# Near steps of a hybrid encoder layer: SyncE's transposes reordered, the first convolution unit in the score banks, the last products with v a slot later

## The edit

For steps t >= 15:

- the six convolution units use the pairs (1, 3, 0, 3, 0, 3) of half banks instead of (0, 3) in turn; pair 1 lies in the score banks of even heads. The first unit waits until VectorE has read the scores that were there, and the first of the last four score products waits for that unit's eviction. Those four products come behind three and five units instead of two and four.
- the products with v of groups 6 and 7 of the tile before are in slots 4 and 5 instead of 3 and 4.
- SyncE issues the two `hT` transposes for step t + 2 at slots 10 and 12 instead of both at slot 13, the x loads for t + 3 behind `Bt` instead of ahead of it, `Wt` at slot 3 instead of 1 and the store that reads it at slot 9 instead of 7.

```diff
@@ -296,7 +296,7 @@
         if 1 <= t <= NS:
             for b in corder(t - 1):
                 ORD[t - 1, "c%d" % b] = len(ORD)
-                ws = (1, 2, 0) if t < NF - 1 else (0, 3)
+                ws = (1, 2, 0) if t < NF - 1 else (1, 3, 0, 3, 0, 3)
                 w = ws[corder(t - 1).index(b) % len(ws)]
                 CV[t - 1, "c%d" % b] = w, sum(v[0] == w for v in CV.values())
 
@@ -362,7 +362,7 @@
         return out + [n * m + k for k, at in (last if t == NS else now).items() if at == s]
 
     def pvslot(t, s):
-        return listed(t, s, 8, {4: 0, 5: 1, 6: 3, 7: 4}, {0: 7, 1: 8, 2: 10, 3: 11},
+        return listed(t, s, 8, {4: 0, 5: 1, 6: 4, 7: 5}, {0: 7, 1: 8, 2: 10, 3: 11},
                       {0: 8, 1: 10, 2: 12, 3: 14, 4: 16, 5: 17, 6: 18, 7: 19})
 
     def ptslot(t, s):
@@ -526,11 +526,11 @@
                 sp_weight(k)
             for s in range(nslots(t) + 1):
                 J = t - 1 - NF
-                if 0 <= J < NF and s == 1:
+                if 0 <= J < NF and s == 3:
                     sp.wait_ge(s_wp, 4 * (J + 1))
                     sp.wait_ge(s_cst, 16 * J)
                     sp.dma_start_transpose(out=Wt[:], in_=flat(Wp[:])).then_inc(s_wT, 16)
-                if 0 <= J < NF and s == 7:
+                if 0 <= J < NF and s == 9:
                     i0 = tile_of(t - 1, 0)
                     sp.wait_ge(s_wT, 16 * (J + 1))
                     sp.dma_start(out=cs_d[i0:i0 + 2].rearrange("u p d s -> p u d s"),
@@ -550,10 +550,11 @@
                         n = 2 * (cc - NF) + 1 - u
                         sp.wait_ge(s_Sc, n + 1)
                         sp.dma_start(out=S_d[tile_of(cc, u)], in_=Sbf[n % 2][:]).then_inc(s_Sd[n % 2], 16)
-                if s == (6 if t < NF - 1 else 13) and t + 2 < NS:
+                if s == (6 if t < NF - 1 else 10) and t + 2 < NS:
                     sp_hT(t + 2, 0)
+                if s == (6 if t < NF - 1 else 12) and t + 2 < NS:
                     sp_hT(t + 2, 1)
-                if s == (7 if t < NF - 1 else 13) and t + 3 < NS:
+                if t < NF - 1 and s == 7:
                     sp_x(t + 3)
                 if t == NS:
                     if s == 2:
@@ -571,6 +572,8 @@
                     sp_wstore(k)
             if 1 <= t < NS:
                 sp_Bt(t - 1)
+            if t >= NF - 1 and t + 3 < NS:
+                sp_x(t + 3)
             if t == NS - 1:
                 for n in range(10):
                     sp_early(n)
@@ -625,7 +628,10 @@
             for s, n in punits(c + 1)[-2:]:
                 pe.wait_ge(*freed(c + 1, n))
         elif w == 1:
-            pe.wait_ge(s_XX, max(0, 2 * c))
+            if c + 1 < NS:
+                pe.wait_ge(s_XX, max(0, 2 * c))
+            if att(c + 1):
+                pe.wait_ge(s_nm, 2 * (16 * (c - NF) + (11 if c + 1 < NS else -1)))
         elif w == 2:
             pe.wait_ge(s_Sa, max(0, nst(c - 1) + 2 if c >= 1 else 0))
         else:
@@ -723,8 +729,10 @@
         t = NS - 1 - i // 2
         if q == 0:
             pe.wait_ge(s_Sa, 2 * (NF - 1))
-            for w in (1, 2):
-                pe.wait_ge(s_cf2[w], convs_on(NS - 1, w))
+            pe.wait_ge(s_cf2[2], convs_on(NS - 1, 2))
+        if q % 16 in (0, 12):
+            m = q // 16 + NF + 1
+            pe.wait_ge(s_cf2[1], convs_on(NS - 1 if m == NS else m - 1 if q % 16 == 12 else m - 2, 1))
         if j == 0:
             for tt in near(i):
                 pe.wait_ge(*freed(tt, "k"))
@@ -775,8 +783,8 @@
             qs = qconv(t)
             for k, b in enumerate(corder(t - 1)):
                 pe_conv(t - 1, b)
-                if k in (1, 3):
-                    for q in qs[k - 1:k + 1]:
+                if k in (2, 4):
+                    for q in qs[k - 2:k]:
                         pe_qk(q)
 
     def pe_far_step(t):
```

## The program it belongs to

```python
h = rms_norm(x, norm_in_g)
proj = jnp.einsum('bsd,de->bse', h, w_in)
z, xbc, dt_raw, q, k, v, ga = jnp.split(proj, PROJ_SPLITS, axis=-1)
xbc = lax.conv_general_dilated(xbc, conv_w.reshape(D_CONV, 1, CONV_CH), ...)
xbc = jax.nn.silu(xbc + conv_b)
...
y_fwd = ssd_chunked(xh, dt_f, A_f, Bm, Cm)
y_bwd = rev(ssd_chunked(rev(xh), rev(dt_b), A_b, rev(Bm), rev(Cm)))
...
# windowed_gqa, for each block of 128 queries and its 384 keys
logits = jnp.einsum('bqkgd,btkd->bkgqt', qb, kb) * scale + bias
m = jnp.maximum(jnp.max(logits, axis=-1, keepdims=True), s)
p = jnp.exp(logits - m)
denom = jnp.sum(p, axis=-1, keepdims=True) + jnp.exp(s - m)
o = jnp.einsum('bkgqt,btkd->bqkgd', p, vb)
...
return x + jnp.einsum('bse,ed->bsd', cat, w_out)
```

## The kernel as it stood

| what | value |
| --- | --- |
| time, three runs | 1794.96 us median, 1760.77 to 1852.54 |
| the profiled execution | 1762.54 us |
| its span, slowest core (others from 1746.6) | 1761.4 us |
| mean granted TensorE clock, slowest core | 0.955 |
| TensorE busy | 1493.1 us, 85% |
| VectorE busy | 1224.2 us, 70% |
| ScalarE busy | 1171.6 us, 67% |
| GpSimd busy | 663.7 us, 38% |
| DMA queue q1 | 313.22 MB, 75.5% of 16 engines' span |
| SyncE's queue around one step's start | two `hT` 3.44 us, two `xf` 2.08 us, `Wt` 1.48 us |
| last `P` of the first `pT` of that step written | 780.36 us |

### One profiled run, no edit

The page is one execution under the profiler, slowest core; times in us unless marked ns, Lnnn a source line. Parts: engine busy times, 40 slices in busy tenths (PEclk is TensorE's granted clock), DMA queues, the critical chain, the costliest instruction groups (busy, mean ns, idle before and its releaser), DMA issues.

```text
span 1761.4 us, 53243 instructions; the slowest of 8 cores (1746.6 to 1761.4 us)
## 1 busy us (share of the span) xinstructions
PE 1493.1 (85%) x15728; PEld 1014.5 (58%) x15728; DVE 1224.2 (70%) x2959; ACT 1171.6 (67%) x2634; POOL 663.7 (38%) x839
## 2 busy tenths in 40 slices
PE   1699889898888888888888885699999999999995
PEld 0577677776667666666766763344444444444442
DVE  2476755467677676677666766587888788888883
ACT  5576666467777777777776765366666666666663
POOL 2010100012222222212221213367777777777774
PEclk9899999999999999899999996899999999999997
DMA  8799994248789789888777779866767677667863
GB/s 228 226 209 276 281 273 114 58 95 183 180 180 184 175 179 177 171 173 160 167 165 158 173 157 251 248 155 162 183 182 175 161 184 186 170 175 175 187 159 94
DMA packets 488916, 316.62 MB, mean 180 GB/s; under 512 B 417696, under 2 KB 424192, under 8 KB 487936
## 3 DMA queue, kind: packets, MB, share of 16 engines
q1 hardware_dynamic: 488640, 313.22, 75.5%
HBM read 139.60 MB, written 72.88 MB: 121 GB/s over the span
## 4 chain that ended last, share of the span: by engine, by line
PE 47%; SPq 14%; issue 10%; DMA 10%; DVE 9%; ACT 8%; POOL 1%; DVEq 1%; ACTq 0%; POOLq 0%
PE PJ L584 17%; PE PJ L1579 8%; PE PJ L1597 6%; DMA pT<-P 4%; SPq L471 4%; PE QP L1638 3%; PE QP L741 3%; DVE Lt L1787 2%; SPq L542 2%; ACT P L925 2%; PE PX L763 2%; DMA xf<-x 2%; DVE LG L1175 1%; SPq L490 1%; PE QP L1625 1%
## 5 line engine op out<-in xcount | busy, mean ns | idle before, releaser
L584 PE MATMUL PJ<-hT,w_sb 128*128 128x256 bf16 x4128 | 517.4, 282 | 23.3 <-DVE xpad L1057 8.6
L584 PEld LDWEIGHTS PJ<-hT,w_sb 128*128 128x128 bf16 x4128 | 410.2, 101 | 99.6 <-issue 33.1
L1175 DVE CUSTOM_DVE_ANT_0 LG<-QP,biasQ_sb,nsk 128x384 f32<-128x384 f32 (+1 forms) x512 | 288.8, 608 | 113.2 <-PE QP L741 97.5
L925 ACT ACTIVATE P<-LG,nm 128x384 bf16<-128x384 f32 (+1 forms) x512 | 306.2, 599 | 85.7 <-DVE nm L1175 45.1
L1597 PE MATMUL PJ<-wo,catT 128*128 128x512 bf16 x1024 | 245.4, 383 | 6.0 <-DMA catT<-catbf 5.9
L1579 PE MATMUL PJ<-wzg,hTc 128*128 128x512 bf16 x1024 | 244.7, 382 | 2.1 <-DMA hTc<-hTs 2.1
L1787 DVE SCALAR_TENSOR_TENSOR Lt<-QP,CBm 128x512 bf16<-128x512 f32 x256 | 175.7, 686 | 60.3 <-ACT QP L1698 52.2
L1597 PEld LDWEIGHTS PJ<-wo,catT 128*128 128x128 bf16 x1024 | 99.1, 98 | 120.2 <-issue 12.9
L1579 PEld LDWEIGHTS PJ<-wzg,hTc 128*128 128x128 bf16 x1024 | 98.0, 98 | 117.7 <-issue 13.0
L1698 ACT ACTIVATE QP<-QP 128x512 f32<-128x512 f32 x256 | 148.8, 582 | 18.3 <-PE QP L1638 18.3
L1311 POOL TENSOR_TENSOR sn<-nm,cf 128x8 f32<-128x8 f32 x64 | 12.8, 200 | 323.9 <-DVE nm L1175 323.9
(11 more groups left out here) (164 smaller groups left out, 3015.4 us busy)
## 6 DMA issues: line engine op xcount, KB each, us to landing
xf<-x SPq DMA_DIRECT2D x64, 512.0 KB, 5.2
xr<-x SPq DMA_DIRECT2D x32, 512.0 KB, 5.6
out<-fin SPq DMA_DIRECT2D x32, 512.0 KB, 3.4
os<-ob SPq DMA_DIRECT2D x31, 512.0 KB, 3.5
oc<-os SPq DMA_DIRECT2D x31, 512.0 KB, 5.4
stg<-w_in SPq DMA_DIRECT2D x24, 512.0 KB, 6.2
xbcs<-xbcT SPq DMA_DIRECT2D x32, 384.0 KB, 4.6
xbc<-xbcs SPq DMA_DIRECT2D x32, 384.0 KB, 4.4
```

What stands on the lines that cost most here:

```text
L584: m = pe.matmul(out[:, c * 256:(c + 1) * 256].rearrange("p (a b) -> p a b", a=2), w_sb[:, kc, col + c * 128:col + (c + 1) * 128], hT[t % 3 ...
L925: ac.activation(P4[g % 3][:, (q % 2) * 2 + par, c0:384], LG[q % 4][:, par, c0:384], AF.Exp, scale=-1.0, bias=nm[m % 2][:, h:h + 1], accum_ ...
L1175: dv.tensor_tensor_reduce(out=LG[q % 4][:, par, c0:384], in0=QK[2 * (q % 2) + par][:, c0:384], in1=biasQ[:, h, c0:384], scale=-1.0, scalar ...
```

## On the chip

Change in run time: -3.8%.

| | before | after |
| --- | --- | --- |
| time of the profiled execution | 1762.54 us | 1693.4 us |
| span of the slowest core | 1761.4 us | 1692.3 us |
| mean granted clock on it | 0.955 | 0.970 |
| TensorE busy | 1493.1 us | 1472.5 us |
| ratio after / before | | 0.9624, 95% interval 0.9596 to 0.9652 |

The median of all four runs after is 1697.08 us (1693.4 to 1782.89); some executions of either kernel had a lower clock on one die, and the ratio leaves them out. By it the change saves 3.8%, some 66 us of 1762.

What follows compares the result with a forecast made beforehand. Waits within the near steps were taken to hold a step at about 47 us: 76.5 us of waits plus 30 us of clock make 107 us, less a quarter 80 us net, from 1762 to about 1682 us, range 1640 to 1735 us.

Steps and rivals of the forecast that it cites:

- the 14 us counted for the new banks: Near steps, first convolution: it no longer waits for the last `QT` eviction, 14.0 us over fourteen steps.
- a quarter given back: Near steps: a quarter of the 107 us gain subtracted, VectorE and ScalarE being busy 32 and 34 us of a 47 us step.
- The waits that were to go: TensorE's waits over fourteen near steps: 39.8 us for `pT`, 22.7 for `Bt`, 14.0 for the last `QT` eviction, 76.5 us together.
- this term of 30 us: Near steps: of about 46 us lost to the half-speed clock over fourteen steps, 30 us counted as coming back.
- The 0.93: Clock over a near step, from which some 7% of fourteen steps, about 46 us, was taken as lost.
- the new wait: Near steps: score products need the first convolution unit's eviction behind ScalarE's table load; 1 us a step in the slower case.
- The x loads: SyncE's queue: `xf`, 2.1 us, counted among what leaves the queue ahead of `Bt` or the first `pT`.
- The strongest way to the other side: Near steps: DMA engines, share 0.86, make transposes late, so moved ones land as late; new wait adds 1 us a step: about 1777 us.

## Looking back

### Why the prediction was right, and which steps of it failed

The forecast was 1682 us, 1640 to 1735, and faster; the kernel took 1697.08 us in the median, 0.9624 of the time before (0.9596 to 0.9652). That it came within about 15 us of the forecast is in part luck: the 14 us counted for the new banks weren't earned, and a quarter given back for another reason happened to cover them.

**The main cause.** TensorE waits less for the transposed probabilities, and two of the five edits are enough for the whole gain: the two transposes of normed x moved out of SyncE's queue at the step's end, and the last products with v one slot later. With these two alone the kernel took 0.9608 of the time before (0.9569 to 0.9647). Each alone gave 0.9735 and 0.9744. They work on one wait: before, SyncE issued the first transpose of the probabilities 4.9 us after these were written, and TensorE, which asked for it in slot 3, stood still for 39.8 us over fourteen steps. After, it was issued 0.3 us after they were written, was asked for in slot 4, and TensorE waited for 3.9 us. The pair isn't the only one: the transposes of normed x and the transpose `Wt` moved, and nothing else, gave 0.9638 (0.9602 to 0.9674).

**The waits that were to go, went.** The forecast took out 76.5 us for the transposed probabilities, the transposed B and the last Q eviction. The profile shows 39.8 to 3.9, 22.7 to 0 and 14.0 to 0: 72.6 us.

**A quarter given back: right in size, only partly in its reason.** The forecast gave back 27 us, a quarter of its gross gain, because VectorE and ScalarE would have little play in a shorter step. Over fifteen steps after against fourteen before, TensorE's waits for ScalarE's `xbcT` grew from 22.8 us (17.1 and 5.7) to 31.5 and 1.4, those for VectorE's `XXd`, an operand of the state product, from 3.2 to 13.9, and gaps of issue by some 10 us: about 30 us. Part of it is two engines with little play, as forecast. Another part isn't play: it is the new bank order turning three waits into one. Taken together, the forecast's waits less its quarter are 49.5 us, and TensorE's idle time in the near stage fell by 46.7.

**The clock was mis-sized.** The forecast took 0.07 of each step's length as lost work, 46 us, and counted 30 us back. Measured, TensorE's busy time for the same near stage fell from 602.6 to 587.2 us: 15.3 us. The step that failed is this term of 30 us, and it explains why the stage is 62 us shorter, not 80. Three things are in it, by an estimate from the granted clock read in stretches of half a microsecond. The 0.93 was the mean of one step; over the 717 us of the near stage it was 0.95, which is 34 us and not 46. Of these 34, 5 us lay where TensorE waited and lost nothing. And 8 us are still lost in the kernel after, most of it behind its 2.10 us waits in four steps. That leaves 21 us to come back; why the busy time fell by only 15.3 of them is open, apart from 2 us or so for 33 more matmuls in the count after. The Trainium skill, page "TensorE: Matmul & The Clock Gate", section "HAM oscillation — how this bites in real kernels", describes a wait for a DMA between groups of matmuls as what puts the array back to half rate. The traces agree, and show it behind a wait for ScalarE too: before, behind a wait of 3.46 us for the transposed probabilities, sixteen matmuls took 3.62 us instead of 1.91, and the mean clock of the stage rose from 0.95 to 0.99 with those waits gone.

```profile
790.72 3.62 PE L584 MATMUL PJ<-hT,w_sb 128*128 128x256 bf16 x16
```

**Credit was given to edits that earn nothing.** The forecast counted the 14.0 us of the Q eviction as a gain of the new banks. The banks alone gave 1.0018 (1.0002 to 1.0034), and the full change without them 0.9613 (0.9552 to 0.9673). The convolutions end at ScalarE: its Silu table load (1.28 us) and first eviction have to come before the score products can go on in the shared bank, so TensorE starts the convolutions 1 us sooner and then waits 2.10 us. From the last projection of a step to the first of the next it is 10.45 us with the new banks and 10.43 with the old. And the longer wait costs clock, which the forecast didn't have: with the banks alone the clock fell to half behind it in seven of fourteen steps, and TensorE's near stage, 12.4 us less idle, was 12.4 us more busy. The forecast said that the new wait was there, and didn't subtract it from the 14.0.

**The x loads cost where they were counted as a help.** The forecast counted them among what is taken from ahead of the transposes of B or of the probabilities. They left the place ahead of B's only and stayed ahead of the probabilities', and nearer to it. Without the later slot for v this costs much: normed x and `Wt` moved gave 0.9638 (0.9602 to 0.9674), with the x loads moved as well it was 0.9859 (0.9829 to 0.9889), and the wait for the probabilities 30.4 us instead of 12.2. With the later slot it costs nothing that was measured: the full change with the x loads put back took 0.9619 (0.957 to 0.9669).

**The strongest way to the other side,** that the DMA engines' load keeps the transposes late, was partly there. Issued sooner, the first transpose of a step took longer: where TensorE waited for it, it came 5.1 us after its issue before, 6.4 us with normed x and `Wt` moved, and 7.6 us with the x loads moved too; in the kernel after a transpose needed up to 8.8 us to land, against 6.1 before. So SyncE's new order without the later slot got 1.4% and not the 2.5 to 3.4% expected of it. In the kernel after, with the x loads where they are, it is the later slot that covers this: with the last products with v put back alone, the kernel took 0.9821 (0.9796 to 0.9845), and the wait for the probabilities was 23.4 us.

### What to carry to other kernels

Where one engine issues all DMAs in order, place each by the time its input is ready, so that a transfer for two steps ahead doesn't stand before the one the next matmuls wait for; but a large load put just ahead of an urgent transpose delays its landing, even if the queue is no longer. Ask for the late operand a slot later too: alone it was worth as much (2.6%) as the reordered transposes, and 1.3% more on top of them, with no cost seen. A wait that is removed counts only if what comes behind it isn't held by the same engine: follow it to the next point where the two engines meet, and subtract what is waited for there. Several short waits merged into one of about the same sum are no gain, and can be a loss, as the clock may fall behind the long one. Count a half clock over the engine's busy time only, over the whole stage and not one step, and ask which of the waits behind which it falls will be left.

### What the runs showed of the hardware

- The landing of a transpose depends on what was issued ahead of it. With 1 MB of x loads just ahead, the two kinds of store issued between them and the probabilities took 6.8 and 7.2 us to land at the median and not 5.1 and 5.7, and the slowest transposes of the probabilities 9.0 us and not 7.1. The median over all transposes of the probabilities is 4.1 us in both: it is the first of each step that is late.
- One and the same wait brings the clock down in some steps and not in others. In the kernel after, TensorE waited 2.10 us for ScalarE in each of fifteen steps, and the clock fell to 0.50 behind it in four; with the new banks alone it fell in seven of fourteen. With normed x's transposes alone moved, it fell behind four of the waits for the probabilities, those of 2.16 to 2.63 us, and the mean clock over 400 to 1000 us was 0.99; in the full change with the last products with v put back, with waits of up to 4.2 us for the probabilities beside those of 2.10 for ScalarE, it was 0.96. What decides between two equal waits, these runs don't show.
- ScalarE's table load takes 1.28 us, and what follows starts 1.30 us after the load did. In the kernel after:

```profile
732.80 0.19 ACT L933 ACTIVATION_READ_ACCUMULATOR P<-LG,nm 128x1 f32 x1
733.00 1.28 ACT L957 ACT_TABLE_LOAD   x1
734.30 0.20 ACT L957 ACTIVATE dum<-cf 128x1 f32<-128x1 f32 x1
734.41 0.58 ACT L920 ACTIVATE xbcT<-QP 128x512 bf16<-128x512 f32 x1
```

The Trainium skill, page "ScalarE: Activation LUTs", section "What ACT_TABLE_LOAD costs", gives about 1283 ns for the load and about 1380 ns of draining with it. The load agrees; the draining isn't seen here, where the activation before it ended at 732.99. The measurement decides: a switch cost 1.3 us.
